# The last norm's weights applied in natural layout, and the router product in four pieces

## What was changed

VectorE applies reciprocal root and norm weights in one instruction, in natural layout, so that `hn` is final before the transposes; GpSimd's eight multiplications and their semaphore are gone. ScalarE takes the high part straight from the transposes in PSUM, and VectorE the low part from PSUM too; TensorE overwrites a PSUM buffer only when its low part is made. The router product is cut in four pieces of 256 tokens, and TensorE's order at the end is piece 0, transposes of tile 6, piece 1, transposes of tile 7, pieces 2 and 3 (before: piece 0 of 512 tokens, transposes of 6 and 7, piece 1).

```diff
--- before.py
+++ after.py
@@ -358,8 +358,8 @@
             sem(n) for n in ("numbers_made", "zeroed", "hot_made", "table_summed", "table_made"))
         h_stored, rows_ready, step = (sem(n) for n in ("h_stored", "rows_ready", "step"))
         moe_in = [sem(f"moe_in{q}") for q in range(NQ)]
-        e_hi, e_lo, xT_hi, hhT_hi, spilled, gffn_in, hn_scaled = (
-            sem(n) for n in ("e_hi", "e_lo", "xT_hi", "hhT_hi", "spilled", "gffn_in", "hn_scaled"))
+        e_hi, e_lo, xT_hi, hhT_hi, spilled, gffn_in = (
+            sem(n) for n in ("e_hi", "e_lo", "xT_hi", "hhT_hi", "spilled", "gffn_in"))
         xb_in, xt_ready, xT_done, a_ready, u_ready, sg_done, hh_done = (
             sem(n) for n in ("xb_in", "xt_ready", "xT_done", "a_ready", "u_ready", "sg_done", "hh_done"))
         ht_ready, hhT_done, y_ready, y_evac, y_stored = (
@@ -467,14 +467,12 @@
                     sp.wait_ge(spilled, 16 * NT)
                     h_rows = h_d.rearrange("(t p) d -> t p d", p=P)
                     for i in range(NT):
-                        sp.wait_ge(hn_scaled, i + 1)
                         sp.dma_start(h_rows[i], hn[:, i, :]).then_inc(h_stored, 16)
                 load_piece(0, q)
             with sp.Fori(0, E - 1) as e:
                 for q in range(NQ):
                     sp.wait_ge(e_lo, e * NQ + q + 1)
                     load_piece(e + 1, q)
-            sp.wait_ge(hn_scaled, NT)
             sp.wait_ge(y_stored, 16)
             sp.dma_start(gfin, t["ln_final"].rearrange("(a d) -> a d", a=1).broadcast_to([P, D])).then_inc(gfin_in, 16)
             sp.wait_ge(e_lo, E * NQ)
@@ -594,9 +592,6 @@
             g.iota(pad_no, pattern=[[0, NB]], base=2 * SEQ, channel_multiplier=1).then_inc(numbers_made, 1)
             pool.wait_ge(gffn_in, 16)
             pool.dma_start(y_d[2 * SEQ:, :], gffn).then_inc(y_stored, 16)
-            for i in range(NT):
-                pool.wait_ge(h_trans, 2 * NT + MT + i + 1)
-                g.tensor_tensor(hn[:, i, :], hn[:, i, :], gffn, ALU.mult).then_inc(hn_scaled, 1)
 
 
             def gather_tokens(at):
@@ -893,7 +888,11 @@
                         norm_rstd(i + q, x1, hn[:, i + q, :])
                 if i:
                     for q in range(i - 2, i):
-                        norm_hi(JF + q, q, hS)
+                        act.wait_ge(h_trans, JF + q + 1)
+                        for z in range(2):
+                            a(hS[0][:, HALF * z:HALF * (z + 1), q * P:(q + 1) * P],
+                              psum[:, 4 + 2 * (q % 2) + z, :].rearrange("p (k s) -> p k s", k=HALF),
+                              ACT.Copy).then_inc(hi_part, 1)
 
 
             def expert_hi(e, q):
@@ -1314,15 +1313,22 @@
             v.memset(r4["cont4"][:, :, 0:1], 0.0).then_inc(zeroed, 1)
             v.memset(cont[:, :, 0:1], 0.0).then_inc(zeroed, 1)
             dve.wait_ge(zeroed, 5 + NT)
+            dve.wait_ge(gffn_in, 16)
             for i in range(0, NT + 2, 2):
                 if i < NT:
                     for c in (2, 3):
                         residual_pair("w_mo", c, i // 2)
                     for q in range(2):
-                        norm_scale(JF + i + q, i + q, x1, hn)
+                        dve.wait_ge(rs_done, JF + i + q + 1)
+                        v.scalar_tensor_tensor(hn[:, i + q, :], x1[:, i + q, :], rstd[:, i + q:i + q + 1], gffn,
+                                               ALU.mult, ALU.mult).then_inc(h_made, 1)
                 if i:
                     for q in range(i - 2, i):
-                        norm_parts(JF + q, q, hS, G_FFN)
+                        for z in range(2):
+                            sl = (slice(None), slice(HALF * z, HALF * (z + 1)), slice(q * P, (q + 1) * P))
+                            dve.wait_ge(hi_part, 2 * (JF + q) + z + 1)
+                            v.tensor_tensor(hS[1][sl], psum[:, 4 + 2 * (q % 2) + z, :].rearrange("p (k s) -> p k s", k=HALF),
+                                            hS[0][sl].bitcast(F32), ALU.subtract).then_inc(hT_part, 1)
 
             for hf in range(NH2):
                 dve.wait_ge(rt_pe, hf + 1)
@@ -1497,7 +1503,9 @@
             def norm_transposes(j, src):
 
                 pe.wait_ge(h_made, j + 1)
-                if j >= 2:
+                if j >= JF + 2:
+                    pe.wait_ge(hT_part, 2 * (j - 1))
+                elif j >= 2:
                     pe.wait_ge(scaled, 2 * (j - 1))
                 for k in range(KD):
                     last = te.transpose(psum[:, 4 + 2 * (j % 2) + k // HALF, (k % HALF) * P:(k % HALF + 1) * P],
@@ -1772,10 +1780,12 @@
                 N_piece("w_mo", c, hS)
 
 
-            def router(hf):
-                pe.wait_ge(hT_part, 2 * (JF + HALF * (hf + 1)))
-                product(psum[0:100, hf, :], lambda z, k: rpadS[z][:, k, :],
-                        lambda z, k: hS[z][:, k, hf * BANK:(hf + 1) * BANK], KD).then_inc(rt_pe, 1)
+            def router(q):
+                pe.wait_ge(hT_part, 2 * (JF + 2 * (q + 1)))
+                last = product(psum[0:100, q // 2, (q % 2) * 2 * P:(q % 2 + 1) * 2 * P], lambda z, k: rpadS[z][:, k, :],
+                               lambda z, k: hS[z][:, k, 2 * q * P:2 * (q + 1) * P], KD)
+                if q % 2:
+                    last.then_inc(rt_pe, 1)
 
             pe.wait_ge(w_lo, NP)
             for i in range(NT // 2):
@@ -1787,9 +1797,11 @@
             wait_evac(pe, len(tiles) - 1)
             pe.wait_ge(pad_lo, 2)
             router(0)
-            for q in range(NT - 2, NT):
-                norm_transposes(JF + q, hn[:, q, :])
+            norm_transposes(JF + NT - 2, hn[:, NT - 2, :])
             router(1)
+            norm_transposes(JF + NT - 1, hn[:, NT - 1, :])
+            router(2)
+            router(3)
             for i in range(NT):
                 pe.wait_ge(lgT_done, i // HALF + 1)
                 last = te.transpose(psum[:, 2, i * NR:(i + 1) * NR], lgT[:, i * P:(i + 1) * P], ident[0:NR, 0:NR])
```

## What the kernel has to compute

```python
def rmsnorm(x, g):
    y = x32 * lax.rsqrt(jnp.mean(x32 * x32, axis=-1, keepdims=True) + EPS)
    return y.astype(x.dtype) * g
...
x = x + memory_attention(h, m, w_mq[l], w_mk[l], w_mv[l], w_mo[l])
h = rmsnorm(x, ln_ffn[l])            # (1, 1024, 1024)
x = x + hier_moe(h, ...)
...
# inside hier_moe; t is h as (1024, 1024)
p_g = jax.nn.softmax((t @ w_rg + b_rg).astype(jnp.float32), axis=-1)
e_logits = (t @ w_re + b_re).astype(jnp.float32).reshape(n_tok, N_GROUPS, EXP_PER_GROUP)
# top-1 of 4 groups, top-2 of the 4 experts in it; SwiGLU experts of width 512
```

## Baseline

| | us |
|---|---|
| median of 3 runs (lowest, highest) | 1544.56 (1542.34, 1546.44) |
| the profiled execution | 1545.97 |
| its span in the profile | 1544.2 |
| TensorE matmuls busy | 1413.1 (92%) |
| VectorE busy | 749.1 (49%) |
| ScalarE busy | 637.9 (41%) |
| GpSimd busy | 195.0 (13%) |
| DMA, bytes moved | 200.05 MB |

### One profiled run, no edit

One profiled execution on the slowest core, in us unless ns is written; L12 is line 12 of the kernel. 1 busy time (PEld: TensorE's weight loads), 2 busy tenths in 40 slices (PEclk: granted clock), 3 DMA queues, 4 the chain that ended last, 5 costly groups with the idle time before them and its releaser, 6 DMA issues.

```text
span 1544.2 us, 21408 instructions
## 1 busy us (share of the span) xinstructions
PE 1413.1 (92%) x8341; PEld 1202.5 (78%) x8342; DVE 749.1 (49%) x842; ACT 637.9 (41%) x955; POOL 195.0 (13%) x281
## 2 busy tenths in 40 slices
PE   5999999899998888999999798979999999999980
PEld 4789998688944447999887568968888888888870
DVE  6545407512155553227312422468564455885557
ACT  6223314311166662127323411334454554875553
POOL 2000022000044430000000000221111111221110
PEclk7999999999999999999999999989999999999995
DMA  4111100111000022214110011275796666997678
GB/s 145 55 55 55 41 15 1 55 55 55 1 1 0 1 90 102 83 55 160 59 40 18 0 41 42 83 288 207 265 342 231 217 217 220 381 398 265 242 274 325
DMA packets 95529, 200.05 MB, mean 130 GB/s; under 512 B 4252, under 2 KB 39192, under 8 KB 95464
## 3 DMA queue, kind: packets, MB, share of 16 engines
q1 hardware_dynamic: 87640, 171.49, 30.8%
q0 software_dynamic: 7824, 27.64, 4.8%
HBM read 173.43 MB, written 25.69 MB: 129 GB/s over the span
## 4 chain that ended last, share of the span: by engine, by line
PE 82%; DVE 7%; issue 4%; ACT 4%; POOL 2%; DMA 1%; SPq 0%; POOLq 0%; DVEq 0%; ACTq 0%
PE psum L1516 14%; PE psum L1517 14%; PE psum L1518 14%; PE psum L1848 9%; PE psum L1839 6%; PE psum L1841 6%; PE psum L1840 6%; PE psum L1767 2%; PE psum L1821 1%; PE psum L1698 1%; PE psum L1699 1%; PE psum L1503 1%; ACT work L863 1%; PE psum L1866 1%; PE psum L1708 1%
## 5 line engine op out<-in xcount | busy, mean ns | idle before, releaser
L1516 PE MATMUL psum<-w_split,act_split 128*128 128x256 f32 x896 | 256.4, 286 | 10.8 <-DVE act_split L1251 5.1
L1517 PE MATMUL psum<-w_split,act_split 128*128 128x256 f32 x896 | 255.4, 285 | 0.0
L1518 PE MATMUL psum<-w_split,act_split 128*128 128x256 f32 x896 | 255.3, 285 | 0.0
L1516 PEld LDWEIGHTS psum<-w_split,act_split 128*128 128x128 f32 x896 | 174.0, 194 | 12.8 <-DVE act_split L1251 5.9
L1839 PE MATMUL psum<-act_split,xT_split 128*128 128x256 f32 (+1 forms) x576 | 183.3, 318 | 0.4 <-DVE xT_split L1429 0.4
L1841 PE MATMUL psum<-act_split,xT_split 128*128 128x256 f32 (+1 forms) x576 | 183.4, 318 | 0.0
L1840 PE MATMUL psum<-act_split,xT_split 128*128 128x256 f32 (+1 forms) x576 | 183.3, 318 | 0.0
L1517 PEld LDWEIGHTS psum<-w_split,act_split 128*128 128x128 f32 x896 | 174.0, 194 | 0.1
L1518 PEld LDWEIGHTS psum<-w_split,act_split 128*128 128x128 f32 x896 | 173.9, 194 | 0.0
L1516 PE MATMUL psum<-act_split,w_split 128*128 128x512 f32 x384 | 151.9, 396 | 9.3 <-DVE w_split L992 9.3
L1517 PE MATMUL psum<-act_split,w_split 128*128 128x512 f32 x384 | 151.3, 394 | 0.0
(11 more groups left out here) (307 smaller groups left out, 2381.3 us busy)
## 6 DMA issues: line engine op xcount, KB each, us to landing
expert_raw_b<-in_w_e SPq DMA_DIRECT2D x64, 1024.0 KB, 8.1
expert_raw_a<-in_w_e SPq DMA_DIRECT2D x32, 1024.0 KB, 5.9
arena<-in_w_in SPq DMA_DIRECT2D x14, 1024.0 KB, 5.2
arena<-in_x SPq DMA_DIRECT2D x16, 512.0 KB, 6.5
arena<-expert_rows SPq DMA_DIRECT2D x16, 512.0 KB, 10.0
arena<-in_w_out SPq DMA_DIRECT2D x4, 1024.0 KB, 5.5
arena<-in_w_mk SPq DMA_DIRECT2D x4, 1024.0 KB, 5.2
arena<-in_w_mv SPq DMA_DIRECT2D x4, 1024.0 KB, 5.2
```

Source lines behind the costliest of these rows:

```text
L1516: te.matmul(o, lhs(0, k), rhs(0, k), start=(k == 0), stop=False)
L1517: te.matmul(o, lhs(0, k), rhs(1, k), start=False, stop=False)
L1518: last = te.matmul(o, lhs(1, k), rhs(0, k), start=False, stop=(k == n - 1))
```

## A guess before measuring

The prediction took the norm of the last four token tiles, after the last projection tile, as what everything waits for. 10 us gained at best, less 1.5 us for clock or expert weights, gave 1536 us, range 1531.5 to 1541.

## Timing with the edit

The kernel needs nearly the same time, 0.44% less.

The changed kernel took 1537.43 us (median of 6 runs, 1535.34 to 1539.65), the kernel before 1544.08 us beside it (1542.34 to 1546.44): ratio 0.9956, 95% interval 0.9945 to 0.9967. On another occasion, five runs of it took 1537.12 us beside 1545.29 us, ratio 0.9946 (0.9932 to 0.9960). It is 0.4 to 0.5% faster, 6.7 and 8.2 us by the medians. The profiled span went from 1544.2 to 1536.3 us.

What follows compares the result with a forecast made beforehand.

Steps and rivals of the forecast that it cites:

- The main cause: After the last projection tile: one VectorE pass per half tile, about 0.7 us each, leaves the exchange between VectorE and ScalarE.
- The sum of the path: From tile 6's transposes through the router's remaining quarters: 10.5 us, ending at 1027.9 instead of 1038.0.
- scaling 1.3 us: VectorE's last scaling in the norm, estimated at 1.3 us, with ScalarE's two copies of tile 4 running beside it.
- transposes of tile 6 begin 6.8 us after the addition: Before these transposes, two VectorE subtractions at 0.7 us free the PSUM buffer at 1017.4.
- these transposes 0.9 us: On TensorE, once the buffer is free: eight transposes take 0.9 us.
- router piece 1 with its 24 steps: On TensorE, between the last two sets of transposes: a quarter product, 24 steps of 0.12, 2.9 us.
- I expect the clock mostly to hold: TensorE at the late norm: idle stretch about 2.4 us instead of most of 12, so its granted clock mostly stays up.
- lets TensorE use tiles 4 and 5 before 6 and 7 are ready: Router product in quarters: TensorE starts on earlier tiles while later ones are normed; no separate size given.
- should shift as a whole: Routing, table and gather hang behind the router and move earlier with it: 10 us at best.
- a round 1.5 us: Taken off the gain for a partial clock fall or for expert weights landing later relative to the routing.
- the end of its multiplications: In the late norm: the change takes GpSimd's multiplications away; no size given.

## Review

### Why the prediction was right, and in which steps it was wrong

**The main cause stands as predicted: the exchange between VectorE and ScalarE behind the last projection tile became shorter.** Before, VectorE multiplied the transposes by the weights, ScalarE made the high part, VectorE the low part, half tile by half tile; the router's last piece waited for the end of it, 19.1 us after the last residual addition. With the norm's new path and the old two router pieces the last low part was made 11.3 us after it, and the kernel took 1534.97 and 1535.17 us on two occasions, against 1544.50 and 1545.29 us for the kernel before. The changed kernel, with four pieces, took 1537.43 and 1537.12 us. The norm's new path alone makes more than the whole gain. It does three things at once that no run takes apart: VectorE's pass by the weights is gone from the exchange, the parts are made straight from PSUM, and GpSimd's multiplications are gone. An estimate from the rows: for the last four tiles the pass by the weights took 5.15 us of the exchange; two pairs of low parts ran 1.45 us longer than the others while GpSimd multiplied; and the scaling of tile 7, 2.62 us beside GpSimd, takes 1.28 us now. That makes 7.9 us, beside 7.8 measured (19.1 less 11.3), so the removed pass would be about two thirds of it.

**The sum of the path was nearly right.** Predicted was an evacuation of the last router values 17.3 us after the addition (1027.9 - 1010.6) instead of 27.4; measured 18.7. Its terms: scaling 1.3 us, measured 1.28; transposes of tile 6 begin 6.8 us after the addition, measured 6.7; these transposes 0.9 us, measured 1.2; router piece 1 with its 24 steps 2.9 us, measured 4.2. These two, run in part at the lower clock, are the miss.

**The step that failed: "I expect the clock mostly to hold".** It was concluded from an idle stretch of about 2.4 us instead of most of 12. TensorE waited 2.2 us for tile 4's low part, and its granted clock was then 0.60 in the mean of the next 4.3 us, in both profiles of the changed kernel. With 18 filler transposes in that gap the clock stayed at 1.00, and the evacuation came 17.1 us after the addition, the predicted 17.3. So this fall cost 1.5 us at the router.

**The step "lets TensorE use tiles 4 and 5 before 6 and 7 are ready" counted the cut of the router product into quarters as part of the gain, and it was a loss.** With the four pieces alone, put into the kernel before, the kernel took 1543.74 us, ratio 0.9997 (0.9987 to 1.0007). On top of the norm's new path four pieces were 1.95 us slower than two: 1537.12 against 1535.17 us. A piece of 512 tokens keeps TensorE busy just until tile 6 may be transposed; a piece of 256 ends 2.2 us too early. The loss is the fall of the clock: with the gap filled, four pieces had the router values ready 17.12 us after the addition, two pieces 17.16 us. So in themselves the quarters brought nothing at the router.

**The step that routing, table and gather behind the router "should shift as a whole" was nearly right.** Of 8.8 us won at the router 7.6 arrived at the experts' first product. In the changed kernel the clock fell already during the table's products (2.9 instead of 2.1 us), and the 36 filler transposes behind them, in large part at 0.50, took 6.3 us and ended last. Against the 10.1 us of the prediction's sum 2.5 us were lost, 1.3 at the router and 1.2 behind it; it had taken off a round 1.5 us, which no row gave. Predicted were 8.6 us of gain, measured 6.7 and 8.2.

**GpSimd.** The prediction named the end of its multiplications and gave it no price. In the kernel before, VectorE's scaling took 0.75 us while GpSimd was idle and 1.4 and 2.6 us for tiles 6 and 7, beside it; the prediction's 1.3 us for the new scaling were right for a VectorE left alone. With a like, slightly smaller load put back into the changed kernel, VectorE's two scalings of tiles 6 and 7 took 4.3 instead of 2.6 us and the router values came 1.2 us later; the kernel took 1536.1 us, so this does not show in the time. There the first expert product came 0.2 us later only, as the second fall of the clock came later and the gather bounded the end again. What GpSimd's load cost in the old exchange, where the low parts too were read beside it, was not run: the kernel before without these multiplications is the untested rival for a part of the gain.

"TensorE: Matmul & The Clock Gate" of the Trainium skill, in "Part 1: The HAM clock gate", says that how many matmuls at a kernel's start run at the lower clock varies from run to run. The traces agree for the start: over the first 100 us the mean granted clock was 0.88 in one execution of the changed kernel and 0.98 in another. At this late stage the place of the fall repeated in the two executions looked at of each: the evacuation stood 18.66 and 18.67 us after the addition with four pieces, and 17.16 us twice with two. Why an idle stretch of 2.2 us brings a fall in one order of TensorE's work and one of 2.3 us brings none in the other stays open.

### What to carry to other kernels

Where two engines hand small tiles back and forth, a pass moved ahead of the exchange takes its own time out of the chain, here about 5.2 us for four tiles by the rows; look as well at what a third engine does beside the exchange, since one VectorE scaling here took 2.62 us beside GpSimd against 0.75 us without it. Before a product is cut so that it can start earlier, look whether the engine then idles in front of its next task; here the order in which TensorE stayed busy on a longer piece finished the product 1.5 us earlier, and the kernel 2 us earlier, than the order in which it had done its short piece and waited. Fillers that bridge a wait are not free when the clock is low: here 36 of them took 6.3 us instead of 5.8 and ended last.

### What the runs showed that I had not expected

- Idle stretches of the same length had different consequences. After 2.2 us the granted clock fell (mean 0.60 over the next 4.3 us); after 2.3 us in the order with two pieces it stayed at 1.00 over the next 5.7 us, twice each.
- An idle stretch of 2.0 us before the table's products is in every one of the profiles; the clock fell during these products in the changed kernel and with the four pieces alone (2.9 us), and behind them in the kernel before and with two pieces (2.1 us).
- With the first fall gone, the second one came later as well: with the 18 fillers the table's products took 2.1 instead of 2.9 us, 26 us after the fillers, so that the first product came 2.8 us earlier for a gain of 1.5 us at the router. With GpSimd's load put back the first fall was there, and the second came later all the same (the table's products took 2.1 us), so the one does not simply follow from the other. What ties them together was not tried.
- A scaling by a column and a row in one instruction with two SBUF inputs (1.28 us for 128x1024) was dearer than the plain scaling with GpSimd idle (0.75 us) and cheaper than the plain scaling beside it (1.41 and 2.62 us); it became 2.7 us itself when GpSimd worked beside it.
